# Keys' phase of a hybrid decoder layer on eight cores: decays one head later than norms, diagonal blocks stored for one load, sub-keys on ScalarE's queue

**Profiler page.** One profiled execution on the slowest core, in us unless ns is written; L12 is line 12 of the kernel. 1 busy time (PEld: TensorE's weight loads), 2 busy tenths in 40 slices (PEclk: granted clock), 3 DMA queues, 4 the chain that ended last, 5 costly groups with the idle time before them and its releaser, 6 DMA issues. The chain is left out here.

```text
span 1129.9 us, 11476 instructions; the slowest of 8 cores (1116.1 to 1129.9 us)
## 1 busy us (share of the span) xinstructions
PE 837.9 (74%) x4118; PEld 601.1 (53%) x4118; DVE 664.5 (59%) x1368; ACT 269.0 (24%) x569; POOL 249.8 (22%) x228
## 2 busy tenths in 40 slices
PE   3899679897899989999999876995344634443454
PEld 2686557785788868888888645981011111011111
DVE  6864365643253114666666743856768586777566
ACT  4585344532132122222221401110101010110000
POOL 1000122110333220000000100556243433424210
PEclk9999989998699998999999988997666767766668
DMA  9708243414521424555455898799999999999995
GB/s 290 271 37 303 77 105 135 142 57 111 215 86 66 152 96 154 181 184 184 182 186 182 273 335 298 231 330 330 337 343 328 343 343 336 333 343 339 331 338 206
DMA packets 56056, 257.51 MB, mean 228 GB/s; under 512 B 14368, under 2 KB 18752, under 8 KB 27200
## 3 DMA queue, kind: packets, MB, share of 16 engines
q0 software_dynamic: 18432, 134.23, 34.8%
q1 hardware_dynamic: 29264, 112.33, 28.6%
q10 hardware_dynamic: 8304, 10.23, 3.4%
HBM read 247.31 MB, written 9.45 MB: 227 GB/s over the span
## 5 line engine op out<-in xcount | busy, mean ns | idle before, releaser
L377 PE MATMUL bank<-act_hi,w_hi 128*128 128x512 f32 x384 | 163.0, 424 | 13.7 <-DVE w_lo L362 12.8
L377 PE MATMUL bank<-act_lo,w_hi 128*128 128x512 f32 x384 | 161.7, 421 | 0.0
L2311 PE MATMUL bank<-w_raw,mixes 128*64 128x512 f32 x144 | 89.7, 764 | 95.3 <-ACT mixes L2356 68.0
L377 PE MATMUL bank<-act_hi,w_lo 128*128 128x512 f32 x384 | 159.9, 416 | 0.0
L2311 PE MATMUL bank<-act_hi_raw,mixes 128*64 128x512 f32 x112 | 77.9, 840 | 96.2 <-ACT mixes L2356 67.3
L403 PEld LDWEIGHTS bank<-act_own,w_raw 128*128 128x128 f32 x768 | 111.2, 203 | 15.0 <-ACT pre_q L1828 5.1
L403 PE MATMUL bank<-act_own,w_raw 128*128 128x64 f32 (+1 forms) x768 | 110.6, 279 | 6.4 <-ACT pre_q L1828 5.0
L2311 PEld LDWEIGHTS bank<-w_raw,mixes 128*64 128x64 f32 x144 | 22.7, 172 | 160.4 <-issue 82.9
L2311 PEld LDWEIGHTS bank<-act_hi_raw,mixes 128*64 128x64 f32 x112 | 18.8, 186 | 150.1 <-issue 75.7
L377 PEld LDWEIGHTS bank<-act_hi,w_hi 128*128 128x128 f32 x384 | 75.3, 196 | 29.8 <-issue 17.7
L377 PEld LDWEIGHTS bank<-act_hi,w_lo 128*128 128x128 f32 x384 | 75.7, 197 | 14.6 <-issue 1.2
(11 more groups left out here) (372 smaller groups left out, 1549.2 us busy)
## 6 DMA issues: line engine op xcount, KB each, us to landing
w_raw<-in_w_values SPq DMA_DIRECT2D x24, 1024.0 KB, 7.0
w_raw<-in_w_att SPq DMA_DIRECT2D x16, 1024.0 KB, 7.5
w_raw<-in_w_mem_kv SPq DMA_DIRECT2D x8, 1024.0 KB, 12.2
w_raw<-in_w_keys SPq DMA_DIRECT2D x8, 1024.0 KB, 10.0
w_raw<-in_w_mix SPq DMA_DIRECT2D x8, 1024.0 KB, 5.8
w_raw<-in_w_out SPq DMA_DIRECT2D x6, 1024.0 KB, 6.9
w_raw<-in_peer_wq SPq DMA_DIRECT2D x6, 1024.0 KB, 25.9
act_lo_raw<-in_peer_wq SPq DMA_DIRECT2D x4, 1024.0 KB, 19.8
```

The source lines that it names most:

```text
L377: mm = pe.matmul(out, w, x, start=(m == 0), stop=(m == SPLIT_MM - 1))
L2311: mm = pe.matmul(bank[0:OWN, 4 + d, :], mixes[:, e % RING, :], cols(V_PLACES[e % V_SLOTS][0], d), start=False, stop=(e == STEPS - 1))
```

**Starting point.**

| what | value |
|---|---|
| three runs | 1133.45, 1135.34, 1187.07 us; median 1135.34 |
| the profiled execution | 1131.89 us; its span 1129.9 us on the slowest core, core 2 |
| spans of the eight cores | 1116.1 to 1129.9 us |
| busy: PE, DVE, ACT, POOL | 837.9 (74%), 664.5 (59%), 269.0 (24%), 249.8 us (22%) |
| DMA | 257.51 MB, 228 GB/s in the mean |
| `delta_keys`, from the first to the last of its time | 95.9 to 254.3 us |
| `attention` | 254.3 to 413.5 us |
| `delta_values` | 413.5 to 675 us |
| `mix_out` and `experts` | 676 to 1129.9 us |

**Computes.**

```python
proj = h @ w_in                                   # gated DeltaNet q,k,v,z | a,b | attention q,k,v | memory q
qkv = silu(causal_conv(gdn_qkv, conv_w))          # 8 heads of 128
k = l2_normalize(k); q = l2_normalize(q) * 128 ** -0.5
g = -exp(a_log) * softplus(gdn_a + dt_bias); beta = sigmoid(gdn_b)
# gated delta rule, chunkwise:
g = cumsum(g)                                     # within a chunk
decay = exp(where(tril, g[:, None] - g[None, :], -inf))
lower = where(strict, (k * beta) @ k.T * decay, 0)
u = solve(lower + I, v * beta); w = solve(lower + I, k * beta * exp(g))
# then a scan over the chunks carries a 128 x 128 state per head
...
z = q_sb @ k_sb.T * 128 ** -0.5                   # stick-breaking attention, 4 heads
a = where(causal, exp(log_sigmoid(z) + after), 0) # after: sum of -softplus(z) over the later keys
...                                               # 4 heads of softmax attention over 256 memory tokens
o = concatenate([o_gdn, o_sb, o_mem]) @ w_out
h = layer_norm(ALPHA * h + o)
# PEER: scores of 128 + 128 sub-keys per head, the best 16 of their sums, and for each of 8 heads
# 16 rows of u and 16 rows of v gathered from tables of 16384 rows of 2048
s1, s2 = q[:, :, 0] @ keys1.T, q[:, :, 1] @ keys2.T
...
out = layer_norm(ALPHA * h + sum(gate * gelu(u[idx] @ h) * v[idx]))
```

**Patch.** Four parts, which don't depend on one another except by time.

1. In `delta_keys` the rows `log_run` get two buffers with a semaphore each. ACT stores the running sums itself and loads the rows of heads 0 and 1; that of head h is loaded at ACT's step of head h, once the other engines have read the row of head h-2. Decays, their exponents, POOL's two multiplications and `lows` of head h-1 come in the round of head h: ACT takes the next head's projection first and scales the last head's keys after it, DVE does `decays(h-1)` after `conv(h)` and `lows(h-1)` after `silu(h)`, POOL cuts head h-1 before the power of head h. The places of PE's steps change from 16, 28, 30 to 14, 34, 36, and those of head 1 (28, 40, 42) become the same.
2. `keep_low` stores, after `low` itself, the four diagonal blocks of the head into a new array in memory, one DMA for each, so that `attention` reads all blocks in one load of 512 KB, and this after the first weight (SK1). Three of the four weight loads at the end go between the stores of the inverses.
3. In `delta_values` the last lowering by DVE goes ahead of two convolutions, ACT splits that weight before it squares, and slots of the output projection's units are given free by an earlier unit.
4. In `mix_out` ACT's queue loads the sub-keys.

```diff
-        BETA_AT, KK_AT, TURN_AT = 16, 28, 30
+        BETA_AT, KK_AT, TURN_AT = 14, 34, 36
...
         def load_runs(eng, h):
             rows = dram["run_rows"].rearrange("(b h) p -> h b p", h=GH)[h]
+            if h > 1:
+                eng.wait_ge(s_diff, h - 1)
+                eng.wait_ge(s_exp_run, h - 1)
...
             def keep_low(h):
                 sp.wait_ge(s_low, h + 1)
                 sp.dma_start(dram["lows"][h], core.low[:, :]).then_inc(core.s_lows, 16)
+                for b in range(SQUARES):
+                    rows, cols = slice(b * SQUARE, (b + 1) * SQUARE), slice(b * SQUARE, (b + 1) * SQUARE)
+                    sp.dma_start(dram["diagonals"][h, b].rearrange("n k i -> k n i"), blocks(core.low[:, :])[rows, :, cols]).then_inc(core.s_lows, 16)
             for h in range(GH):
                 sp.wait_ge(s_y, h + 1)
                 sp.dma_start(dram["keys"][h], y[:, h % 2, :]).then_inc(s_y_stored[h % 2], 16)
-                if h:
+                if h == 2:
+                    keep_low(0)
+                if h > 1:
                     keep_low(h - 1)
...
             # ACT
-            exp_runs(0)
-            exp_decays(0)
-            for h in range(1, GH):
-                if h > 1:
-                    take(h)
-                    take_betas(h - 1)
+            squares(1)
+            for h in range(2, GH):
+                take(h)
+                if h > 2:
+                    load_runs(act, h)
+                scale_keys(h - 1)
                 core.split_hi(act, after(h + 2))
-                exp_runs(h)
+                if h == 2:
+                    exp_runs(0)
+                    exp_decays(0)
+                    load_runs(act, 2)
                 tanh(h)
+                exp_runs(h - 1)
+                exp_decays(h - 1)
+                take_betas(h - 1)
                 squares(h)
-                exp_decays(h)
-                scale_keys(h)
...
             # DVE, lows(h)
-                    dve.wait_ge(core.s_lows, 16 * h)
+                    dve.wait_ge(core.s_lows, 16 * (SQUARES + 1) * h)
...
         # attention, SP
-            for h in range(GH):
-                for b in range(SQUARES):
-                    sp.dma_start(block_rows(h, b), block_source(dram["lows"], h, b)).then_inc(s_blocks, 16)
-            for c in range(ATT0 + RAW, VAL0 + 2):
+            core.load_unit(sp, ATT0 + RAW)
+            sp.wait_ge(core.s_lows, 16 * (SQUARES + 1) * GH)
+            sp.dma_start(squares.rearrange("p k i -> p (k i)"), dram["diagonals"].rearrange("h b n k i -> (h b n) (k i)")).then_inc(s_blocks, 16)
+            for c in range(ATT0 + RAW + 1, VAL0 + 2):
                 core.load_unit(sp, c)
...
         # delta_values, DVE: the last head's lowering
                         conv(h + 1, V, (0, 1))
+                        if h + 2 == GH:
+                            lower(PIECES)
                     if more and n == LAST:
                         conv(h + 1, V, (2, 3))
-                        if h + 2 == GH:
-                            lower(PIECES)
...
         # mix_out
         @block.sync
-            sp.dma_start(keys[:, :, :], dram["peer_keys"].rearrange("p (s k) -> p s k", s=2)).then_inc(s_keys, 16)
             core.load_unit(sp, UNITS - 1)
         @block.scalar
+            act.dma_start(keys[:, :, :], dram["peer_keys"].rearrange("p (s k) -> p s k", s=2)).then_inc(s_keys, 16)
```

More of the change, by code:

```diff
@@ L777, in delta_keys @@
         pre, y, th = sb("pre_k", [P, PAD + T]), core.turned[:, 0:2, :], core.turned[:, 2, :]
-        log_run, decay = sb("log_run", [P, T]), sb("decay", [P, 2, T])
+        log_run, decay = sb("log_run", [P, 2, T]), sb("decay", [P, 2, T])
         k_beta, k_beta_t, k_end = sb("k_beta", [P, T]), sb("k_beta_t", [P, T]), core.turned[:, 3, :]
@@ L788, in delta_keys @@
             sem("gates_" + n) for n in ("in", "split", "projected", "copied", "turned", "dve", "act", "sums"))
-        s_run_rows, s_run_kept, s_log_run = sem("run_rows"), sem("run_rows_kept"), sem("log_runs_loaded")
+        s_run_rows, s_run_kept, s_log_run = sem("run_rows"), sem("run_rows_kept"), [sem(f"log_runs_loaded{r}") for r in range(2)]
         s_strict, s_zero_tile = sem("strict_mask"), sem("zero_tile")
@@ L827, in load_runs @@
             rows = dram["run_rows"].rearrange("(b h) p -> h b p", h=GH)[h]
-            eng.dma_start(log_run[:, :].rearrange("p (b n) -> p b n", b=TB), rows.partition_broadcast(P)).then_inc(s_log_run, 16)
+            if h > 1:
+                eng.wait_ge(s_diff, h - 1)
+                eng.wait_ge(s_exp_run, h - 1)
+            eng.dma_start(log_run[:, h % 2, :].rearrange("p (b n) -> p b n", b=TB), rows.partition_broadcast(P)).then_inc(s_log_run[h % 2], 16)
         @block.sync
@@ L923, in _ @@
             mm.then_inc(s_g_turned, 1)
-            project(1, (20, TURN_AT))
+            project(1, (20, 30))
             turn_keys(0)
-            project(1, (TURN_AT, 40))
+            project(1, (30, 40))
             pe.wait_ge(s_g_dve, 6)
@@ L934, in _ @@
             for h in range(1, GH):
-                betas, kk, keys = (BETA_AT, KK_AT, TURN_AT) if h > 1 else (28, 40, 42)
-                project(h + 1, (0, betas))
+                project(h + 1, (0, BETA_AT))
                 turn_betas(h - 1)
-                project(h + 1, (betas, kk))
+                project(h + 1, (BETA_AT, KK_AT))
                 products(h - 1)
-                project(h + 1, (kk, keys))
+                project(h + 1, (KK_AT, TURN_AT))
                 turn_keys(h)
-                project(h + 1, (keys, SPLIT_MM))
+                project(h + 1, (TURN_AT, SPLIT_MM))
             core.project_plain(pe, bank[:, 6, 0:OWN], SQ0, core.act_own[:, :, PAD:PAD + OWN])
@@ L1093, in decays @@
                 d = decay[:, h % 2, :]
-                chain.link(dve.tensor_tensor(blocks(d), blocks(log_run[:, :]), over_columns(column(G_RUN, h)), ALU.subtract))
+                chain.link(dve.tensor_tensor(blocks(d), blocks(log_run[:, h % 2, :]), over_columns(column(G_RUN, h)), ALU.subtract))
                 dve.tensor_scalar(d, d, 0.0, None, ALU.min).then_inc(s_diff, 1)
@@ L1177, in _ @@
             columns(0)
-            decays(0)
-            for h in range(1, GH):
+            conv(1)
+            lower(2)
+            silu(1)
+            lower(2)
+            norms(1)
+            columns(1)
+            for h in range(2, GH):
                 more = h + 2 <= GH
                 conv(h)
+                if h == 2:
+                    decays(0)
+                decays(h - 1)
                 if more:
-                    lower(1)
+                    lower(2)
                 silu(h)
-                decays(h)
+                if h == 2:
+                    lows(0)
                 lows(h - 1)
@@ L1190, in _ @@
                 columns(h)
-                lower(2 if more else PIECES)
+                if more:
+                    lower(1)
+            decays(GH - 1)
+            lower(PIECES)
             assert lowered[0] == PIECES * len(split_units)
@@ L1207, in _ @@
                 pool.tensor_tensor(blocks(d), blocks(d), over_blocks(strict[:, :]), ALU.mult).then_inc(s_masked, 1)
+            inv_norms(0)
+            pool.wait_ge(s_strict, 1)
+            inv_norms(1)
+            cut(0)
+            for h in range(2, GH):
+                cut(h - 1)
+                inv_norms(h)
+            cut(GH - 1)
 def attention(core):
@@ L1293, in _ @@
             for h in range(GH):
+                if h in (2, 4, 6):
+                    core.load_unit(sp, VAL0 + 1 + h // 2)
                 for b in range(SQUARES):
                     sp.dma_start(block_source(dram["inverses"], h, b), block_rows(h, b)).then_inc(s_kept_inverses, 16)
-            for c in range(VAL0 + 2, VAL0 + RAW):
-                core.load_unit(sp, c)
+            core.load_unit(sp, VAL0 + RAW - 1)
             sp.wait_ge(s_params, 16)
@@ L2609 @@
     dram["run_rows"] = nc.dram_tensor("run_rows", (TB * GH, P), F32).ap()
+    dram["diagonals"] = nc.dram_tensor("delta_diagonals", (GH, SQUARES, TB, SQUARE, SQUARE), F32).ap()
     for name in ("keys", "key_ends", "lows", "inverses"):
```

38 lines of the change are left out of this document (20 added, 18 removed).

**Predicted.** PE sets the pace up to `mix_out`, DMA in `experts`. 8.7 - 1.5 + 0 + 17.5 + 2 + 6.6 = 33.3 us off 1131.9 gives 1098.6, or 1102 us on the runs' median; range 1086 to 1118.

**Outcome.** Run time went down by 3.5%.

The changed kernel takes 1095.0 us (median of four runs) against 1135.6 us: the ratio is 0.965, 95% interval 0.961 to 0.969. The forecast was 1102 us; 40.6 us were gained where 33.3 were expected.

The account below looks back on a forecast made before the run.

Parts of the forecast that it names:

- The keys' second head: Start of the keys' phase: project(4) 11.7 us sooner, less 3.0 for a lower clock, so 8.7 us gained.
- a store of the lows takes 7.7 us to land: Keys' start: head 0's stores, issued from 142.3, land near 150, and only then may lows(1) begin.
- the 2 us that the prediction estimated by it: Keys, at lows(1): 128-byte rows might make the lows land some 2 us late, once, the sum 2 us smaller.
- The later heads: Keys' later heads: the wait stays 1.8 us, no gain (bounds 6 lost, 2.5 gained); barrier 1.5 us later.
- Attention: Start of attention: SK1 loaded first removes PE's 11.48 us wait and 6.3 us of slow clock; 17.5 taken, bounds 11 and 18.
- one issue of 512 KB where 32 stood: Attention's block loads: one issue replaces 32, and DVE starts earlier; no separate size given.
- Values' end: End of delta_values: lowering ahead of two convolutions ends the 3.30 us wait sooner; 2 us gained, bounds -1 and 5.
- Sub-keys: mix_out: loading on ScalarE's queue removes PE's 7.29 us wait; 6.6 us gained, bounds 3 and 7.
- The slower one: Rival, keys: the single `low` tile paces every head through its stores; 1151 us if they take 20 us; chance 0.05.
- The start that gives nothing: Rival, keys' start: five stores hold lows(1) until 160 or later and the clock stays down; 1111 us; chance 0.15.
- the weight that stays late: Rival, attention and mix_out: SK1 or the sub-keys stay late; 1106, 1112 or, both, 1116 us; chance 0.11.
- More than forecast: Rival: lows' stores land in 2 to 3 us and the clock holds; 1091 to 1094 us; chance 0.12.

Follow-up runs that it names:

- The run with two tiles: The changed kernel with two tiles for the lows, so one head's lows don't wait for the stores of the head before; 1092.2 us, ratio 0.960.
- the run with SK1's weight first: The changed kernel without the diagonal blocks' stores, SK1's weight loaded first in attention and the 32 block loads right behind it; 1094.1 us, ratio 0.966.
- the run with the late stores: The changed kernel with the last head's five stores of the lows issued in attention behind SK1's load, not ahead of the barrier; 1099.7 us, ratio 0.967.

**Why the prediction was right, and where it was not.**

**The keys' second head: right mechanism, one term mis-sized.** Project(3) is no longer held by the row; the lows of heads 0 and 1 meet, and the second waits for five stores. The step "a store of the lows takes 7.7 us to land" failed: on core 2 all five had landed 1.7 us after the last issue and 4.0 after the first. The median of the earlier trace rows came from stores issued 0.9 to 1.0 us behind the load of the next head's row. The kernel before has six such pairs, of which this is the one issued from 150 to 165 us, and two stores without such a load, issued from 235 to 256 us (count, KB each, median to landing):

```profile
keys_log_run<-run_rows ACTq DMA_DIRECT2D x1, 256.0 KB, 6.8
delta_lows<-low SPq DMA_DIRECT2D x1, 256.0 KB, 6.4
```

```profile
delta_lows<-low SPq DMA_DIRECT2D x2, 256.0 KB, 2.0
```

In the changed kernel only the store of head 1 is issued beside such a load (6.3 us), and the medians are

```profile
delta_lows<-low SPq DMA_DIRECT2D x8, 256.0 KB, 2.0
...
delta_diagonals<-low SPq DMA_DIRECT2D x32, 16.0 KB, 1.7
```

From the gates to project(4) core 2 took 41.1 us instead of 54.8, so 13.7 were gained and not 11.7, and no lower clock followed there (I had taken off 3.0). The lows of head 0 began 1.6 us later than the sum had it (at 141.98, on a clock that runs 0.84 us ahead of the kernel before), which took back part of the early landing. PE's two waits there are 4.8 us, not nearly 8. Core 2 was among the better cores: on core 0 the stores held DVE 5.67 us, 9.5 were gained (42.8 instead of 52.3), and 4.6 us of lower clock followed; between the medians of the cores it is 12.1 us, and on five of the eight the clock fell. The run with two tiles shows that DVE's wait is due to the stores: without it head 3 is turned 49.1 to 49.2 us after the gates on each of the cores 0 to 5, where it was 50.7 to 54.6. The four stores of the blocks add nothing to it that shows: with the store of `low` alone the wait is as long (the run with SK1's weight first).

The Trainium skill, "DMA: Bandwidth & Descriptors", Specifications, says that transfers under 512 bytes are read, modified and written. The stores of the blocks, in 128-byte rows, landed in 1.7 us, those of the lows in 2.0; the 2 us that the prediction estimated by it did not show.

**The later heads: the step "no gain" was wrong.** The wait was 1.38 us instead of 1.8, since the chain from the turning took 4.74 us (160.70 to 165.44) instead of 4.9 and PE's work behind it covered 3.4 instead of 3.1. That is the smaller part. I had the clock's price in hand, 1.7 us for one fall in the earlier trace rows, and used it against the new wait at the start; but I did not ask what becomes of the falls that the old waits of 1.88 us caused, three in the five heads of core 2 and 27 in the 40 of all cores. They are gone. From project(4) to the attention core 2 took 83.6 us instead of 88.8, though the barrier comes 1.6 us later. The run with the places two products later brings waits and falls back, 6.4 us from head 3 to head 7.

**Attention: right, with a new cost missed.** The wait at sv and the slow stretch gave 17.6 us where I took 17.5: core 2 starts SQ1's products 18.1 us earlier than before (251.07 instead of 269.17) and the products of L1323 (now L1359), behind MQ1, 35.7 us earlier (264.64 instead of 300.32). But at the phase's start 1.6 us were lost: the barrier, later by the four stores as forecast, leaves PE idle for 2.5 us and its first products run at 1.2 GHz. The prediction charged the barrier's delay and not the clock behind it; the run with the late stores shows both, 1.6 us each. So core 2 gained 16.0 us in the phase; the median of the cores is 14.8, because the wait at sv was 8.0 to 13.1 us before, by core, and the forecast took core 2's 11.48 for all. The time of sv came out right in part by luck: SK1's weight landed 5.2 us after its issue and not 8, and what then held the split was ScalarE's own exponent ahead of it (L1463, 243.74); the copy of sv was forecast for 271.2 on the old clock and ended at 271.8. And the prediction credited "one issue of 512 KB where 32 stood" with nothing on PE's path, which the run with SK1 first confirms.

**Values' end:** 0.6 to 0.9 instead of 2 us; waits of 2.3 us for v_beta and 1.1 to 2.7 us for the low part took the place of 3.3 us.

**Sub-keys:** 6.8 us to the scores and 0.5 to the gather, 6.6 forecast. The gathers filled the empty stretch.

**The rivals.** The slower one, stores that pace each head, did not come: beyond head 1 DVE waits for no store. The start that gives nothing and the weight that stays late fell too. "More than forecast", at 1091 to 1094 by early stores and a clock that holds, is nearest to what came (1095.0), but its gain in the clock was put at the start of the phase and lay in the later heads.

**What to carry to other kernels.**

Where an engine's waits repeat, look at the clock behind each as well as at the wait: here 0.46 us per head decided over another 4.6 us in four heads. Charge an issue ahead of a barrier with what the idle engine's clock does behind it. Before data is rearranged for one large transfer, try to move the transfer that is waited for ahead of the small ones; here that alone gave all. And place a step so that what follows it on its engine covers the chain to the next need: counted in products (18 of them and the transposes covered a chain of 4.7 us), the place can be worked out.

**What the runs showed of the hardware.**

After waits of 1.36 to 1.39 us in each later head the granted clock stayed 1.00 in 32 of 32 cases of the changed kernel, and in more than 200 of seven other runs without an exception; with 1.81 to 1.84 us it fell in 20 of 32 (PE's steps two products later), with 1.85 to 1.90 us in 27 of 40 (the kernel before), for 1.6 us lost each time. After single waits of 2.5 to 3.4 us it fell on some cores and stayed on others: behind the barrier's wait of 2.5 us on eight of eight cores of the changed kernel, but on four of eight with PE's steps six products earlier. Behind a barrier's wait of 0.96 or 0.97 us it stayed on all 48 cores of six kernels. Sixteen transposes took 1.91 us behind a wait of 0.96 us and 3.52 behind one of 2.55.

A store of 256 KB landed in 2.0 us alone and in 6.4 to 10.8 us where a load of 256 KB had been issued about 1 us ahead of it (core 2 of the kernel before).
